# Weight loads ordered behind x loads, a first projection block run between x tiles, and state tails moved within the mixer projections

**Profiler page.** How to read it: one execution, slowest core, us unless ns; L and a number is a source line. 1 busy time by engine, 2 the same in 40 slices (tenths; PEclk the granted TensorE clock), 3 DMA queues, 4 the chain that set the end, 5 groups by cost and what they waited for, 6 DMA issues and landing times.

```text
span 3100.7 us, 49999 instructions; the slowest of 8 cores (3092.3 to 3100.7 us)
## 1 busy us (share of the span) xinstructions
PE 3014.4 (97%) x18762; PEld 1602.2 (52%) x19111; DVE 1800.9 (58%) x2725; ACT 653.4 (21%) x801; POOL 463.0 (15%) x430
## 2 busy tenths in 40 slices
PE   6999999999999999999999999999999999999998
PEld 4555555555555555555555455555555555555555
DVE  5766534673575367267677663366636726744764
ACT  4111123220121022022341111332102202201213
POOL 1111111111111111111311111111111111111120
PEclk8999999999999999999999999999999999999999
DMA  9776788877886987787887667778687678768783
GB/s 187 111 101 61 66 68 66 69 66 67 74 70 62 77 70 66 68 75 64 90 100 109 75 66 72 64 69 73 63 72 71 62 72 74 71 63 77 72 111 124
DMA packets 824746, 243.26 MB, mean 78 GB/s; under 512 B 803492, under 2 KB 815132, under 8 KB 821916
## 3 DMA queue, kind: packets, MB, share of 16 engines
q0 software_dynamic: 745632, 191.13, 69.3%
q1 hardware_dynamic: 74448, 47.15, 6.3%
q10 hardware_dynamic: 4428, 1.77, 0.3%
HBM read 403.54 MB, written 17.02 MB: 136 GB/s over the span
## 4 chain that ended last, share of the span: by engine, by line
PE 89%; DMA 5%; DVE 3%; issue 2%; ACT 1%; SPq 0%; DVEq 0%; ACTq 0%
PE pB L408 43%; PE pA L408 42%; DMA sb_ar<-st_ffn 2%; PE pB L710 2%; DMA o_ffn_s<-sb_ar 1%; DVE sb_ar L424 1%; DMA sb_mix<-xp 1%; DVE sb_mix L435 1%; PE pA L1037 0%; PE pB L1037 0%; PE pC L526 0%; ACT sb_ar L446 0%; PE pC L1037 0%; DVE sb_ar L435 0%; PE pA L1030 0%
## 5 line engine op out<-in xcount | busy, mean ns | idle before, releaser
L408 PE MATMUL pB<-sb_hT,sb_wr 128*128 128x512 bf16 (+3 forms) x5738 | 985.3, 328 | 14.4 <-ACT sb_mix L444 4.3
L408 PE MATMUL pA<-sb_hT,sb_wr 128*128 128x512 bf16 (+3 forms) x5738 | 984.2, 328 | 12.0 <-DVE sb_ar L613 4.5
L408 PEld LDWEIGHTS pB<-sb_hT,sb_wr 128*128 128x128 bf16 x5856 | 508.8, 98 | 470.3 <-issue 15.0
L408 PEld LDWEIGHTS pA<-sb_hT,sb_wr 128*128 128x128 bf16 x5856 | 507.8, 98 | 463.9 <-issue 7.0
L435 DVE SCALAR_TENSOR_TENSOR sb_ar<-sb_ar,sb_vecs 128x1042 f32<-128x1042 f32 (+1 forms) x752 | 605.8, 825 | 161.6 <-ACT sb_ar L444 119.1
L444 ACT ACTIVATE sb_ar<-sb_ar,sb_vecs 128x1042 f32<-128x1042 f32 (+1 forms) x352 | 256.1, 775 | 1162.9 <-DVE sb_ar L424 1160.5
L408 PE MATMUL pB<-sb_mix,sb_wr 128*128 128x512 bf16 (+2 forms) x2726 | 473.7, 327 | 3.2
L408 PE MATMUL pA<-sb_mix,sb_wr 128*128 128x512 bf16 (+2 forms) x2735 | 474.1, 327 | 2.7
L378 POOL DMA_DIRECT2D sb_wr<-w_up x176 | 200.9, 1141 | 1125.9 <-PE pA L408 563.7
L408 PEld LDWEIGHTS pB<-sb_mix,sb_wr 128*128 128x128 bf16 x2784 | 240.9, 98 | 222.6
L408 PEld LDWEIGHTS pA<-sb_mix,sb_wr 128*128 128x128 bf16 x2784 | 241.0, 98 | 222.3
(11 more groups left out here) (98 smaller groups left out, 917.5 us busy)
## 6 DMA issues: line engine op xcount, KB each, us to landing
sb_wr<-w_up POOLq DMA_DIRECT2D x176, 512.0 KB, 9.0
sb_wr<-w_in POOLq DMA_DIRECT2D x68, 512.0 KB, 7.9
sb_wr<-w_down POOLq DMA_DIRECT2D x96, 352.0 KB, 5.9
sb_wr<-w_out POOLq DMA_DIRECT2D x32, 512.0 KB, 8.8
sb_mix<-xp SPq DMA_DIRECT2D x8, 1024.0 KB, 14.8
yp<-sb_mix SPq DMA_DIRECT2D x8, 1024.0 KB, 4.8
sb_mix<-sb_ar SPq DMA_DIRECT2D x96, 66.9 KB, 4.7
sb_mix<-sb_ar SPq DMA_DIRECT2D x96, 66.8 KB, 5.7
```

What stands on the lines that cost most here:

```text
L408: S.op("pe", lambda e, j=j, k=k, c0=c0, n=n: e.matmul(ps[:, c0:c0 + n], lhsT=wr[:, base + k, :], rhs=rhs_fn(k)[:, c0:c0 + n], start=(j == ...
```

**Starting point.**

| | us |
|---|---|
| Median of three runs | 3102.52 |
| The profiled execution's own time | 3102.09 |
| Its span on the slowest core (others from 3092.3) | 3100.7 |
| TensorE matmuls busy | 3014.4 (97%) |
| VectorE busy | 1800.9 (58%) |
| ScalarE busy | 653.4 (21%) |
| TensorE waits in the mixers' products: `pB L862` on VectorE / `pB L710` on VectorE | 1.5 / 2.2 |
| TensorE waits of the norm's statistics, `pB L485` on VectorE | 2.3 |

**Computes.**

```python
for i in range(DEPTH):
    h = rmsnorm(x, norm1_g)
    proj = einsum('btd,de->bte', h, w_in)          # 2048 -> 4352 columns
    # split: u_pool 512 | gate_b, gate_c, h_b 768 each | glu_a, glu_g 768 each
    y_pool, new_pool = multiscale_pool(st_pool, u_pool, ...)   # windows 2, 4, 8, 16; then a 128x128 map per group
    c_b, new_sconv = causal_dwconv(st_sconv, gate_c * h_b, sconv_w)   # 3 taps
    y_sconv = gate_b * c_b
    v = glu_a * sigmoid(glu_g)
    c_c, new_cconv = causal_dwconv(st_cconv, v, cconv_w)              # 31 taps
    y_cconv = silu(rmsnorm(c_c + cconv_b, cconv_norm_g))
    x = x + concat(y_pool, y_sconv, y_cconv) @ w_out
    h2 = rmsnorm(x, norm2_g)
    up_c, new_ffn = causal_dwconv(st_ffn, h2 @ w_up, ffn_conv_w)      # 3 taps, 11264 columns
    x = x + (silu(up_c[..., :D_FF]) * up_c[..., D_FF:]) @ w_down
y = rmsnorm(x, final_norm_g)                       # and all new states are outputs
```

**Change tried.**

- Each of the first three weight loads waits for an x tile to land (tiles 0, 3 and 9), and the later ones stand behind them in the queue. The loads of the vectors, of the counts and of the pooling map are issued later.
- The first 512 columns of the first projection (`first_block`) run in a half of `pC`, four weight steps after each of the tiles 4 to 7. The two other blocks follow one after the other behind all tiles, each waiting only for its own x tiles, with `x_rms` between them.
- The diagonals of `x_rms` are made by ScalarE inside the last x tile (`x_inv`), not by VectorE. In odd tiles ScalarE takes half of the second copy too.
- `deferred` entries run at weight step 9 of a chunk, not at its end. The norm's statistics run at step 8 (before 7), the pooling product at 9 (7), the first convolution at 10 (8).
- The SiLU of the convolution outputs is split from `cc_norm_out` and put later in the order for every second one.

```diff
@@ -354,7 +354,7 @@
...
-    cstate = {"i": 0}
+    cstate = {"i": 1}
...
@@ -362,6 +362,8 @@
...
     wstate = {"i": 0}
+    xgate = [0, 3, 9]
...
@@ -375,14 +377,17 @@
...
         res = [("w", h) for h in hs]
+        gate = [("xl", xgate.pop(0))] if xgate else []
         S.op("pool", lambda e: e.dma_start(out=wr[:, base:base + nk, :], in_=src_ap),
-             writes=res, dma=True)
+             reads=gate, writes=res, dma=True)
         return base, res
...
     deferred = []
+    first_chunk = [True]
+    first_w = []
...
@@ -395,7 +400,7 @@
...
-        base, wres = wload(src_ap, nk)
+        base, wres = first_w[0] if first_chunk else wload(src_ap, nk)
         psn = next_ps()
...
@@ -403,6 +408,25 @@
...
         deferred.clear()
+        if first_chunk:
+            first_chunk.clear()
+            bl = blks(width)
+            for bi, (c0, n) in enumerate(bl):
+                if bi == len(bl) - 1:
+                    for step, fn in mids:
+                        fn(other)
+                if bi == 0:
+                    continue
+                rt = [("ht", ti, hf) for ti in range(len(tiles)) if c0 <= tiles[ti][3] < c0 + n for hf in range(2)]
+                for j, k in enumerate(order):
+                    S.op("pe", lambda e, j=j, k=k, c0=c0, n=n: e.matmul(
+                        ps[:, c0:c0 + n], lhsT=wr[:, base + k, :], rhs=rhs_fn(k)[:, c0:c0 + n],
+                        start=(j == 0), stop=(j == nk - 1)),
+                        reads=wres + rt, writes=[psn])
+            for f in pend:
+                f()
+            return psn
         for j, k in enumerate(order):
...
@@ -412,8 +436,9 @@
...
                     fn(other)
-        for f in pend:
-            f()
+            if j == min(9, nk - 1):
+                for f in pend:
+                    f()
         return psn
...
@@ -571,7 +596,7 @@
...
         xi, xr = xin[ti % NXI], xin_res[ti % NXI]
-        S.op("sp", lambda e: e.dma_start(out=xi[0:n, :], in_=src[r0:r0 + n, :]), writes=xr, dma=True)
+        S.op("sp", lambda e: e.dma_start(out=xi[0:n, :], in_=src[r0:r0 + n, :]), writes=xr + [("xl", ti)], dma=True)
...
@@ -593,43 +618,62 @@
...
                 dve_tt(hT[:, half * 8:(half + 1) * 8, col0:col0 + cut], src_v[:, :, 0:cut], gv, ALU.mult, [psn, "gain"],
-                       [("h", c) for c in range(half * 8, half * 8 + 8)])
+                       [("ht", ti, half)] + [("h", c) for c in range(half * 8, half * 8 + 8)])
                 src_v = src_v[:, :, cut:n]
-            if half == 0 and not cut:
-                act(dst_v, src_v, AF.Copy, [psn], [("xt", ti, half)])
-            else:
-                S.op("dve", lambda e, dst_v=dst_v, src_v=src_v: e.tensor_copy(out=dst_v, in_=src_v), reads=[psn], writes=[("xt", ti, half)])
-        for half in (1, 0):
+            na = 0 if cut else (8 if half == 0 else 4 * (ti % 2))
+            if na:
+                act(dst_v[:, 0:na, :], src_v[:, 0:na, :], AF.Copy, [psn], [("xt", ti, half, 0)])
+            if na < 8:
+                S.op("dve", lambda e, dst_v=dst_v, src_v=src_v, na=na: e.tensor_copy(out=dst_v[:, na:8, :], in_=src_v[:, na:8, :]),
+                     reads=[psn], writes=[("xt", ti, half, 1)])
+        if ti == len(tiles) - 1:
+            x_inv()
+        for half in ((0, 1) if ti % 2 else (1, 0)):
             cut = max(XCUT - col0, 0)
...
             gv = V(("n1g", 0), half * 8, 8).unsqueeze(2).to_broadcast([128, 8, n - cut])
-            dve_tt(hT[:, half * 8:(half + 1) * 8, col0 + cut:col0 + n], xv, gv, ALU.mult, [("xt", ti, half), "gain"],
-                   [("h", c) for c in range(half * 8, half * 8 + 8)])
-    def x_rms(psn):
+            dve_tt(hT[:, half * 8:(half + 1) * 8, col0 + cut:col0 + n], xv, gv, ALU.mult, [("xt", ti, half, 0), ("xt", ti, half, 1), "gain"],
+                   [("ht", ti, half)] + [("h", c) for c in range(half * 8, half * 8 + 8)])
+    def x_inv():
         nt = len(tiles)
...
         S.op("dve", lambda e: e.reciprocal(out=ssq.ap[:, 0:nt], in_=ssq.ap[:, 0:nt]), reads=ssq.res, writes=ssq.res)
+        for ti, (src, r0, n, col0) in enumerate(tiles):
+            act(tb[1].ap[0:n, col0:col0 + n], identF[0:n, 0:n], AF.Copy, ssq.res + ["identF"],
+                [("dg", ti)] + (tb[1].res if ti == 0 else []), scale=ssq.ap[0:n, ti:ti + 1])
+    def x_rms(psn):
         ps = PS[psn]
         for ti, (src, r0, n, col0) in enumerate(tiles):
-            dg = tb[1].ap[:, col0:col0 + n]
-            dve_ts(dg[0:n, :], identF[0:n, 0:n], ssq.ap[0:n, ti:ti + 1], ssq.res + ["identF"], [("dg", ti)] + (tb[1].res if ti == 0 else []))
-            S.op("pe", lambda e, dg=dg, n=n, col0=col0: e.matmul(
-                ps[:, col0:col0 + n], lhsT=onesF.ap[0:n, :], rhs=dg[0:n, :], start=True, stop=True),
+            S.op("pe", lambda e, n=n, col0=col0: e.matmul(
+                ps[:, col0:col0 + n], lhsT=onesF.ap[0:n, :], rhs=tb[1].ap[0:n, col0:col0 + n], start=True, stop=True),
                 reads=[("dg", ti)] + onesF.res, writes=[psn])
         act(R0[:], ps[:, 0:TH], AF.Copy, [psn] + tb[1].res, ["R0"])
+    def first_block(ks):
+        if not first_w:
+            first_w.append(wload(wcols(w_in_d, 0, 0, 16, D_POOL + 3 * D_SC + D_CC), 16))
+        base, wres = first_w[0]
+        for k in ks:
+            S.op("pe", lambda e, k=k: e.matmul(pC[:, 0:512], lhsT=wr[:, base + k, :], rhs=hT[:, k, 0:512],
+                                               start=(k == 0), stop=(k == 15)),
+                 reads=wres + [("ht", ti, hf) for ti in range(4) for hf in range(2)], writes=[("pC", 0)])
...
         x_load(ti)
+    for ti in range(len(tiles)):
+        x_turn(ti)
+        if 4 <= ti < 8:
+            first_block(range(4 * ti - 16, 4 * ti - 12))
+        if ti + NXI < len(tiles):
+            x_load(ti + NXI)
     S.op("sp", lambda e: e.dma_start(out=vecs[:, 16:NV], in_=vecs_d[:, 16:NV]), writes=["vecs"], dma=True)
     S.op("sp", lambda e: e.dma_start(out=cnt[:], in_=cnt_d.rearrange("p (a b) -> p a b", a=4)), writes=["cnt"], dma=True)
-    for ti in range(len(tiles)):
-        x_turn(ti)
-        if ti + NXI < len(tiles):
-            x_load(ti + NXI)
     midq.append((9, x_rms))
...
@@ -672,13 +716,11 @@
...
         TI, TO, cut = NI + NS, NO + NS, NI - NO
-        S.op("pool", lambda e, l=l: e.dma_start(out=poolw[:], in_=pool_w_d[l].rearrange("g c d -> c g d")),
-             writes=["poolw"], dma=True)
...
                 st = pre_stats.pop()
-                midq.append((7, lambda psn: st.finish(psn, R0[:, 0:st.width], ["R0"], 1.0 / D)))
+                midq.append((8, lambda psn: st.finish(psn, R0[:, 0:st.width], ["R0"], 1.0 / D)))
...
@@ -740,7 +782,7 @@
...
             elif i > 1:
-                midq.append((8, lambda psn, i=i: cconv_pe(psn, i - 2)))
+                midq.append((10 if i == 2 else 8, lambda psn, i=i: cconv_pe(psn, i - 2)))
             psn = proj(w_in_d, l, o4 + D_CC + i * 128, TI)
...
@@ -751,6 +793,9 @@
...
                 dve_tt(sga, sga, R0[:, 0:TI], ALU.mult, sg.res + ["R0"], sg.res)
+            elif i == 0:
+                mul_r(sga[:, 0:512], pC[:, 0:512], 0, 512, ("pC", 0), sg.res)
+                mul_r(sga[:, 512:TI], ps[:, 512:TI], 512, TI, psn, sg.res)
             else:
...
@@ -777,6 +822,9 @@
...
                     op1=ALU.mult)
+        def cc_silu_out(i):
+            yt = E[2]
             act(slot(2 * i)[:, 0:TO], yt.ap[:, 0:TO], AF.Silu, yt.res, ccres(i))
...
@@ -863,18 +911,20 @@
...
                 act(d[:, 0:TO], ps2[:, 0:TO], AF.Copy, [psn2, "vecs"], dr, scale=V(("psc", l), g))
-            deferred.append(lambda: midq.append((7, pool_mm)))
+            deferred.append(lambda: midq.append((9, pool_mm)))
+        S.op("pool", lambda e, l=l: e.dma_start(out=poolw[:], in_=pool_w_d[l].rearrange("g c d -> c g d")),
+             writes=["poolw"], dma=True)
         sconv(0, after_c=[lambda: cconv_sample(5, E[1], 22, 31), lambda: cconv_sq(4)],
...
         pool_group(3)
-        sconv(2, after_c=[lambda: cc_norm_out(0)], after_h=[lambda: cc_norm_out(1)])
+        sconv(2, after_c=[lambda: cc_norm_out(0)], after_h=[lambda: cc_silu_out(0), lambda: cc_norm_out(1), lambda: cc_silu_out(1)])
         pool_group(2)
-        sconv(3, after_c=[lambda: cc_norm_out(2)], after_h=[lambda: cc_norm_out(3)])
+        sconv(3, after_c=[lambda: cc_norm_out(2)], after_h=[lambda: cc_silu_out(2), lambda: cc_norm_out(3), lambda: cc_silu_out(3)])
         pool_group(1)
-        sconv(4, after_c=[lambda: cc_norm_out(4)], after_h=[lambda: cc_norm_out(5)])
+        sconv(4, after_c=[lambda: cc_norm_out(4)], after_h=[lambda: cc_silu_out(4), lambda: cc_norm_out(5), lambda: cc_silu_out(5)])
         pool_group(0)
...
```

**Estimate beforehand.** TensorE was taken to bound the kernel, busy for 97% of the span and idle for about 86 us. Head 12, state transposes 11, pooling copy 4 and later pieces 3 sum to 30 us, so 3072 us, range 3056 to 3090 us.

**After the run.** Run time went down by 0.87%.

The changed kernel takes 3074.99 us (median of five runs; the lowest is 3072.89 us). The ratio to the kernel before is 0.9913, with a 95% interval from 0.9891 to 0.9936: about 27 us less. In two of the five runs the four cores of one die ran at a lower granted clock and took longer (3236 and 3616 us), and two of the five of the kernel before were slow as well (3483 and 3518 us); the ratio and its interval are from the others, 3072.89 to 3074.99 us against 3098.55 to 3102.52 us.

The account below looks back on a forecast made before the run.

Parts of the forecast that it names:

- the way to a slower time: Head and mid-projection tails: late first weights hold the transposes behind the early block, tails wait for VectorE; kernel ends at 3112 us.
- the first term: Mixer stages: the state transposes' 20 waits for ScalarE, 11.6 us, nearly vanish with tails half a projection earlier; 11 us.
- the second: Mixer stages: the 4.3 us wait on the pooling product's scaled copy goes, the SiLU no longer before it; 4 us.
- second term: Head: shared copies and weights held back behind x end the x tiles earlier; 5 us.
- the block order: Head: a third of the second projection runs between x tiles, only the 176-column block waits for their end; 6 to 7 us.

**Why the prediction was right, and where its sum was not.**

The time of 3072 us was forecast and 3074.99 us measured, a ratio of 0.9913 (0.9891 to 0.9936). **The main cause of the gain is in the mixer stages, which give 19 of the 25 us that a typical core (the median of the eight) gained: TensorE no longer waits there for ScalarE, in two places that cost it 11.6 and 4.3 us of waits.** With only the mixer edits on the kernel before, it took 3079.55 us, 20 us less than the 3099.5 us of the kernel before run beside it, with the head as it was.

1. *The state transposes' wait for ScalarE should nearly vanish once the tails (the transposes of new state rows and their copies) run in mid-projection, 11 us.* Right. The 20 waits of 11.6 us are gone. With the tails alone put back at the end of their projection, all 20 returned (11.7 us) and the kernel took 3083.68 us; on the typical core that is 9.8 us more than the changed one. The sum had no term for the 2.6 us that tails in mid-projection now wait for VectorE; that wait was named only as a part of the way to a slower time.

2. *The wait for the pooling product's scaled copy should go once the SiLU no longer stands before it on ScalarE, 4 us.* Right: the two waits, 4.3 us, are gone. The list leaves out what follows such a wait. Behind 6 of the 16 waits of the kernel before (eight cores, two layers) TensorE went on at the 1.2 GHz level (a granted clock of 0.57 in the next 4 us on core 2) and the projection there took 1.7 us longer, which is 1.3 us for the average core. With the SiLU alone put back in the changed kernel it took 3084.15 us, and the mixer stretches of the two layers lose 4.9 and 5.4 us, 10 us together. There the waits are 2.8 and 2.9 us and the lower clock followed 14 of the 16. The 10 us are therefore the worth of the order in the changed kernel, not what it cost the kernel before; no run moved the SiLU alone there.

3. *Later statistics, pooling product and first convolution, 3 us.* The lists of waits agree, and no run has this step alone. TensorE's waits at these three places were 6.0 us on the slowest core of the kernel before and are 2.3 us on that of the changed kernel, 3.7 us less. With 9.0 us from the first term (11.6 less 2.6 us) and 5.6 us from the second (4.3 and 1.3 us), the rows of the two kernels account for some 18 of the 19 us.

4. *The head, 12 us: 6 to 7 us from the block order and 5 us from earlier x tiles.* This step failed in its second term: the typical core gained 5.4 us. From VectorE's last product on x to the second projection took 16.0 us before and 6.9 us after, so the block order gave 9 us, more than forecast. But that last product started at 55.6 us and not at 51.8 us: the x tiles, forecast 5 us earlier, ended 3.8 us later. The first 512 columns of the first projection (the early block) were to run in the gaps between x tiles. Their weights landed only at 37 us, so TensorE waited 12.1 us with the transposes of x tiles 5 to 9 behind the block in its queue, and the load of the last x tile behind those. With the block's 16 matmuls moved behind the x tiles and all else as changed, the last product started at 44.0 us, the second projection at 56.1 us, 11.8 us better than before, and the kernel took 3066.86 us; on the typical core that is 7 us less than the changed one. So the 12 us were there in the other head edits, and the early placement of the block cost more than half of them.

5. *The way to a slower time: the first weights land late and hold the transposes behind the early block.* This happened. It was priced so that the head grows; it took 6.4 us of the head's gain instead (the second projection starts at 62.5 us against 56.1 us with the block behind the tiles), and the other head edits gave more than that. Late issue is not what delayed the weights: with the load issued 8.4 us earlier the kernel took 3074.27 us and the block still waited 11.4 us. The small packets of weights take turns with the large ones of x (340 of each from 19 to 27 us), so the load lands when x lets off.

The total came out close since the mixers gave about what was forecast, 19 us for 18 us; the head gave 6.6 us less than its 12 us. Some 2 us of that miss were made good by luck, as the slowest core of the changed kernel ended nearer to the typical one than that of the kernel before.

What stays open: by the timelines the 20 gaps beside the state transposes sum to about 16 us, 13 us less the 2.6 us of new waits, and 9.8 us came back when the tails were put back. In layer 0 the convolution pieces took 1.5 us more in the changed kernel; the rest is not accounted for. Why the lower clock follows some of the waits for the copy and not others is not shown either.

**What to carry to other kernels.**

A matmul placed early in an in-order queue needs its weights there by then as well as its data; when they are late it holds everything behind it, here the transposes that free the buffers of the next loads. On an in-order engine, what frees a bank that another engine is about to need goes ahead of work that still waits for a third engine. A listed wait of the matmul engine is a lower bound, since the work behind it may run at the lower clock (1.5 to 1.7 us more behind 14 of 16 waits of 2.8 to 2.9 us, and 1.7 us behind 6 of 16 waits of 2.0 to 2.3 us). Undoing one edit in the changed kernel tells what the edit is worth there; it is not always what the kernel before paid.

**What the runs showed of the hardware.**

A weight load of quarter-KB packets landed when the queue of large packets beside it ran dry, almost whatever its issue time: issued at 9.99 us or at 1.56 us, it let TensorE go at 37.3 us both times, and where x flowed on to 39 us it landed only at 44.2 us, issued at 9.67 us. While both queues had work they moved the same number of packets, 340 each from 19 to 27 us, one of about 7 KB and the other of a quarter of a KB. From 33 to 38 us, with x nearly stopped, its queue moved 2679 packets, after 835 in the 22 us before.

The granted clock behind a wait in an otherwise busy stretch differs from core to core: behind one wait of 2.3 us it was 1.00 on one core and 0.57 on another in the next 4 us.
